# Settling two search limits between attention pairs, and one mask step per pair, in a sparse-attention decoder trunk

## The chip, the cores and the metric

The kernel runs on one core of one Trainium2 chip, as one launch. The metric is device time in microseconds (us). Engines: TensorE (PE, its weight loads PEld), VectorE (DVE), ScalarE (ACT), GpSimd (POOL), SyncE (SP).

## The reference

Two layers of a decoder trunk for a prompt of 1024 tokens and 8 x 4 sample tokens, model width 1024. Layer 0 has sparse attention, layer 1 a short gated convolution, each followed by a SwiGLU block. The part that matters here is the attention of the prompt:

```python
sc = indexer_scores(qib, wib, ki, valid[None])     # per query: a score for every key
_, sel = lax.top_k(sc, topk)                       # topk = 256; 129 of 516 for samples
return sparse_attend(qb, take_rows(k, sel), take_rows(v, sel), sel <= qpos[None, :, None])
```

All outputs are float32.

## The kernel before

**Selection instead of gathering.** Attention runs over all keys, with a mask that takes out those which are not in the top 256 of a query. The queries are cut into 8 tiles of 128 rows; tile i has 128(i+1) keys. Tiles 0 and 1 need only the causal mask. Tiles 2 to 7 and the samples (one block of 32 rows by 516 scores) are "entries", in the order 7, 6, 2, 5, 4, 3, samples. Their scores lie in `s_all` and `s_smp`.

**The search.** `dve_select` (L1558) finds each row's limit, the value of the 256th largest score, by setting the bits of a float one after another in 32 rounds, each with a count of the scores at or above a candidate. The DVE counts five entries. ACT counts the two longest, entries 0 and 1 (tiles 7 and 6, `NA = 2`), with a sign function between its projection work (L894). A sum of signs can't tell a tie exactly, so the limits of these two are settled exactly after the search, L1653 to L1661: per entry a select of what lies above the limit, a maximum, a reduction to the smallest, and a count with that as candidate; then three small operations for both. L1662 forms all seven limits. This happens on the DVE before `dve_att`. PE runs the rest of the projection (L589) beside search and settling.

**The attention.** 64 pairs n of heads (8 per tile, i = n // 8), each of two halves g. Each engine has its own loop over n:

- PE (`pe_att`): transposes of half 0 (L1846, and L1851 for key blocks from 4 on, from n = 32), values of pair n-1 (L1864), transposes of half 1, scores of pair n+3 (L1835), then up to two chunks of the next modulation matrix (L1877, pairs 0 to 25), whose weights stream through `wraw`.
- DVE (`dve_att`): the mask steps of loop n (`dve_masks_at`), copy of the second transposes of half 0 (L1937, from n = 32), reciprocal of pair n+1 (L1929), the low part of the output of pair n-1 (L1943), copy for half 1, and the minimum over scores plus mask for both halves of pair n+3 (L1922).
- ACT: copy of the first transposes, exponentials (L1966) of pair n+2, the high part of the output (L1978).
- POOL: after the reciprocal, normalises both halves of a pair (L2003).

The order of every engine's work is written out by hand, and an engine runs its instructions in that order. PE's transposes of a half wait until the ones before them have been copied out of their bank:

```python
if i >= 4:
    after(pe, evb, turned_b(n, g) - 1)
```

PE's scores of a pair wait for the minima of the pair before.

**The masks.** `dve_mask_step` (L1664) makes one entry's mask in six steps: 0 restore the sign and count what is above the limit (L1673, L1674), 1 the number of ties that may stay and where the ties are (L1676, L1677), 2 a running sum over the ties (L1679), 3 and 4 two combinations (L1681, L1683), 5 the mask in bf16 (L1685). Every step waits for its own result (`link`). There are 42 steps in all, in the order of tiles 2, 3, 4, 5, 6, 7, samples. `dve_masks_at` (L1693) gives loop n the steps from 3n // 2 to 3(n+1) // 2, one and two in turn, in loops 0 to 27. Their scratch `mscr` lies where from pair 32 on the probabilities lie. The reload of rows 6 and 7 of y (L1383, SP) waits for the seventh mask, as these rows hold the scores of tiles 6 and 7; behind it SP waits for the last minimum and reloads rows 4 and 5 (L1388).

Of the kernel before, what the change touches and what calls it, by code (L numbers as in the profile page):

```python
# [7 lines left out]
F32 = mybir.dt.float32  # L8
# [4 lines left out]
ALU = mybir.AluOpType  # L13
AX_X = mybir.AxisListType.X

P = 128
D = 1024
KT = D // P
SEQ = 1024
# [18 lines left out]
NEG = -3e38  # L38
# [96 lines left out]
for _m in range(N_OUT):  # L135
# [17 lines left out]
AREA = {"raw": WB, "ring": WB + 4096, "tA": WB + 8192, "sums": WB + 9248, "tB": WB + 10272, "t12": WB + 11328,  # L153
        "zs": WB + 11856, "y": WB + 12288, "half1": WB + 20736, "gap": WB + 35520, "half0": WB + 36656}
# [191 lines left out]
def program(nc, x_prompt, x_sample, c_prompt, c_sample, cache_k, cache_v, cache_kidx, state_conv, page_table,  # L346
# [12 lines left out]
    with ExitStack() as ctx:  # L359
        def sem(name):  # L360
            return ctx.enter_context(nc.semaphore(name))
# [6 lines left out]
        def place(at, *specs):  # L368

            with ExitStack() as inner:  # L370
                if at:
                    inner.enter_context(nc.sbuf_tensor(f"pad{next(pads)}", [P, at], F32))
                return [inner.enter_context(nc.sbuf_tensor(n, s, d)) for n, s, d in specs]

        def layout(*specs):
            return place(AREA["y"], *specs)
# [31 lines left out]
        th = (th0, th1)  # L408
# [35 lines left out]
            ("psgB", [P, 2, CH], F32), ("pafB", [P, 2, CH], F32), ("qcB", [P, 2, CH], F32), ("ktok", [P, 4, 256], F32),  # L444
            ("junkB", [P, 384], BF16))
        (_c, junkC) = layout(("_c", [P, A0 + 4416], F32), ("junkC", [P, LS], BF16))
        qst = qst_[:]
        ada_stage = qstage[:].rearrange("p (a x) t -> p a (x t)", a=4)[:, 2:4, :]
        cm = qstage[:].rearrange("p k t -> p (k t)")
# [60 lines left out]
        mask_rdy = sem("mask_rdy")  # L510
# [55 lines left out]
        def split_hi(act, seg, k, mm_free, per=0, it=None, cols=P):  # L566

            u = UP0[seg] + k
            slot, cnt = raw_count(seg, k, per, it)
            act.wait_ge(w_loaded[slot], cnt)  # L570
            if seg == "out":
                act.wait_ge(wq_loaded[slot], 16 * WQ_LOADS[slot] + 48 * out_loads(k))
            after(act, up_mm, mm_free)
            act.activation(uhi[:, u % WR, :, 0:cols], wraw[:, slot, :, 0:cols], ACT.Copy).then_inc(up_hi, 1)
# [304 lines left out]
        def act_ada_taken(act, sg):  # L879

            act.wait_ge(ada_turn, G0 + sg + 1)
            m = ADA0 + 8 * sg
            act.activation(mod[:, m:m + 8, :].rearrange("p (b j) c -> p b j c", j=2),
                           bank[ada_bank(sg)][:, 0:256].rearrange("p (j b c) -> p b j c", j=2, b=4)[:, :, :, 0:9], ACT.Copy)\
                .then_inc(ada_read, 1)
# [479 lines left out]
        BITF, BITI, WIR, HM, BS = 32, 64, 100, 104, 192  # L1365
        NA = 2
# [185 lines left out]
        def link(dve, ins):  # L1552

            ins.then_inc(sel, 1)
            nsel[0] += 1
            dve.wait_ge(sel, nsel[0])

        def dve_select(dve, entries):  # L1558


            E = len(entries)
            cnt, ge, kk, sig, th, cand, inc = range(7)
            held = {ge: 384, kk: 400, inc: 416}

            def v(j, a=0, b=E):

                return bank[5][:, held[j] + a:held[j] + b] if j in held else bv[:, BS + E * j + a:BS + E * j + b]
# [4 lines left out]
            one = lambda r, j: v(r, j, j + 1)  # L1572
# [54 lines left out]
            with dve.Fori(0, 32) as i:  # L1627
# [21 lines left out]
            tiny = 1.1754943508222875e-38  # L1649
            link(dve, dve.scalar_tensor_tensor(out=v(th, 0, NA), in0=v(th, 0, NA), scalar=tiny, in1=v(th, 0, NA),  # L1650
                                               op0=ALU.is_ge, op1=ALU.mult))
            for j in range(NA):
                s, rows, L, k = entries[j]  # L1653
                A = relu[:, j, 0:L]
                link(dve, dve.tensor_scalar(A, s, one(th, j), -NEG, ALU.is_le, ALU.mult))
                link(dve, dve.tensor_tensor(A, A, s, ALU.max))
                link(dve, dve.tensor_reduce(one(cand, j), A, AX_X, ALU.min))
                link(dve, dve.tensor_scalar(A, s, one(cand, j), 0.0, ALU.is_ge, ALU.add, accum_out=one(cnt, j)))
            link(dve, dve.tensor_tensor(v(ge, 0, NA), v(cnt, 0, NA), v(kk, 0, NA), ALU.is_ge))
            link(dve, dve.tensor_tensor(v(inc, 0, NA), v(ge, 0, NA), v(cand, 0, NA), ALU.mult))  # L1660
            link(dve, dve.tensor_tensor(v(th, 0, NA), v(th, 0, NA), v(inc, 0, NA), ALU.max))  # L1661
            link(dve, dve.tensor_tensor(v(cand), v(th), v(sig), ALU.mult))  # L1662

        def dve_mask_step(dve, entries, j, step):  # L1664

            E = len(entries)
            s, rows, L, k = entries[j]
            out = mask_s[0:rows, :] if j == 6 else mask_of((7, 6, 2, 5, 4, 3)[j])
            A, B = mscr[0:rows, 0, 0:L], mscr[0:rows, 1, 0:L]
            t = bv[0:rows, BS + 5 * E + j:BS + 5 * E + j + 1]  # L1670
            n = bv[0:rows, BS + j:BS + j + 1]
            if step == 0:
                link(dve, dve.tensor_scalar(s, s, bv[0:rows, BS + 3 * E + j:BS + 3 * E + j + 1], None, ALU.mult))  # L1673
                link(dve, dve.tensor_scalar(A, s, t, 0.0, ALU.is_gt, ALU.add, accum_out=n))  # L1674
            elif step == 1:
                link(dve, dve.tensor_scalar(n, n, -1.0, float(k), ALU.mult, ALU.add))  # L1676
                link(dve, dve.tensor_scalar(A, s, t, None, ALU.is_equal))  # L1677
            elif step == 2:
                link(dve, dve.tensor_tensor_scan(B, A, A, 0.0, ALU.add, ALU.max))  # L1679
            elif step == 3:  # L1680
                link(dve, dve.scalar_tensor_tensor(out=A, in0=B, scalar=n, in1=A, op0=ALU.is_le, op1=ALU.mult))  # L1681
            elif step == 4:
                link(dve, dve.scalar_tensor_tensor(out=B, in0=s, scalar=t, in1=A, op0=ALU.is_gt, op1=ALU.add))  # L1683
            else:
                dve.tensor_scalar(out, B, -1.0, -BIG, ALU.add, ALU.mult).then_inc(mask_rdy, 1)  # L1685
                nmask[0] += 1
                dve.wait_ge(mask_rdy, nmask[0])
# [4 lines left out]

        def dve_masks_at(dve, entries, n):  # L1693

            for x in range(3 * n // 2, 3 * (n + 1) // 2 if n < 28 else 0):
                dve_mask_step(dve, entries, (2, 5, 4, 3, 1, 0, 6)[x // 6], x % 6)


        def smp_turn_k(pe, b, a):
# [107 lines left out]
        def mask_of(i):  # L1807
            return cneg[:, P - P * i:2 * P] if i < 2 else masks[:, S_AT[i]:S_AT[i] + L_OF[i]]
# [76 lines left out]
        def act_pair_chunks(act, n):  # L1885

            for sg, at in LAST_PAIR.items():
                if n == at + 1:
                    act.wait_ge(ada_mm, ADA0 + 8 * sg + 8)
                    act.wait_ge(ada_turn, G0 + sg - 1)  # L1890
                    act.activation(ada_stage[:, sg % 2, :], bank[1 + 2 * (sg % 2)][:, 0:256], ACT.Copy).then_inc(ada_stg, 1)
                if n == at + 3:
                    act_ada_taken(act, sg)
# [67 lines left out]
        def act_exp(act, n, g):  # L1961
            i = n // 8
            act.wait_ge(p_min, 2 * n + g + 1)
            at = 2 * (n % NSLOT) + g
            p = prob(n, g)
            act.activation(p, p, ACT.Exp, bias=bv[:, MX + at:MX + at + 1], scale=-1.0,  # L1966
                           accum_out=bv[:, SM + at:SM + at + 1]).then_inc(p_exp, 1)

        def act_turned(act, n, g):
            w = min(n // 8 + 1, 4) * P  # L1970
            act.wait_ge(tpa_mm, turned(n, g))
            after(act, pv_mm, n - 1)
            act.activation(PT[:, n % 2, g, 0:w], bank[4][:, 0:w], ACT.Copy).then_inc(eva, 1)

        def act_out(act, n):
            i, t = divmod(n, 8)
            act.wait_ge(pv_mm, n + 1)
            act.activation(hhi[:, t, P * i:P * i + P], bank[6 + n % 2][:, 0:P], ACT.Copy).then_inc(o_hi, 1)  # L1978

        def act_att(act):  # L1980
            for n in range(LA - 1):
                for g in range(2):
                    act_exp(act, n, g)
            for n in range(NPAIR):
                for g in range(2):
                    act_turned(act, n, g)
                    if n + LA - 1 < NPAIR:
                        act_exp(act, n + LA - 1, g)
                    if n and g == 0:
                        act_out(act, n - 1)  # L1990
                act_pair_chunks(act, n)
                if n in (49, 52, 55, 58):
                    split_hi(act, "out", (n - 49) // 3, MM0["out"])
            act_out(act, NPAIR - 1)
# [1514 lines left out]
```

## Time and profile before

| what | value |
|---|---|
| runs (3) | median 2651.13 us, from 2643.75 to 2652.72 |
| profiled execution, its span | 2645.1 us, 51365 instructions; its time beside the span isn't listed |
| PE busy | 2503.9 us (95%) |
| DVE busy | 1797.7 us (68%) |
| ACT busy | 1127.1 us (43%) |
| POOL busy | 1286.0 us (49%) |
| search's end (last round's end to L1662) | about 373 to 383 us |
| attention | 382 to about 649 us |

The span is from the first to the last instruction on the core. A PE matmul's end is modelled, so a busy PE isn't PE at its peak. An entry such as [1.27 <-PE PS L1835] behind an instruction is the time its engine was idle before it, and what ended that idle time. "Loop n" means an engine's n-th pass through the pairs.

### The profile page before, as it was taken

What the parts mean: (1) busy time and instruction counts of PE and PEld (TensorE: products, weight loads), DVE (VectorE), ACT (ScalarE), POOL (GpSimd) and SP (SyncE); (2) the same over time, 40 slices, a digit from 0 to 9 for tenths busy, and PEclk for the clock granted to TensorE, in tenths of its full rate; (3) what the DMA queues carried; (4) which work ended last, traced back from release to release, by engine and by line L of the source; (5) the groups of instructions that cost most, each with busy time, mean ns of one, the idle gap of its engine ahead of it and who ended that gap; (6) DMA issues with size and microseconds to landing.
All of it is one profiled execution on the core that took longest, in us unless ns stands there. A gap on an engine that the chain in (4) does not pass through costs nothing.

```text
span 2645.1 us, 51365 instructions
## 1 busy us (share of the span) xinstructions
PE 2503.9 (95%) x20020; PEld 2304.4 (87%) x20020; DVE 1797.7 (68%) x3095; ACT 1127.1 (43%) x2070; POOL 1286.0 (49%) x973
## 2 busy tenths in 40 slices
PE   5979999999998999999999989999889999999999
PEld 4847864677898999999999989999889999999998
DVE  6388988665248666656667687767695665656775
ACT  5155656775135444444212363332454444442223
POOL 2403652443135656556544535545355656555444
PEclk8999999999899999999999999999999999999999
DMA  9205557202334444344985233328324434369731
GB/s 321 78 22 160 174 206 254 63 2 81 114 102 113 139 130 162 122 152 143 342 328 183 97 97 106 106 90 328 100 85 150 155 117 161 126 210 364 288 131 70
DMA packets 316388, 407.98 MB, mean 154 GB/s; under 512 B 40816, under 2 KB 227032, under 8 KB 313338
## 3 DMA queue, kind: packets, MB, share of 16 engines
q1 hardware_dynamic: 316154, 404.75, 45.7%
q8 instruction: 160, 2.62, 0.4%
q14 instruction: 74, 0.61, 0.1%
HBM read 284.85 MB, written 119.85 MB: 153 GB/s over the span
## 4 chain that ended last, share of the span: by engine, by line
PE 65%; DVE 15%; DMA 6%; issue 5%; POOL 4%; ACT 3%; SPq 2%; DVEq 0%; ACTq 0%; POOLq 0%
PE PS L589 9%; PE PS L2456 9%; PE PS L2458 9%; PE PS L2457 9%; PE PS L2500 5%; PE PS L2502 5%; PE PS L2503 5%; PE PS L1835 3%; PE PS L1864 2%; PE PS L1846 2%; DMA t_scratch<-stage 2%; POOL ring L2775 2%; DMA a_scratch<-stage 1%; DVE s_all L1532 1%; POOL stage L2788 1%
## 5 line engine op out<-in xcount | busy, mean ns | idle before, releaser
L2456 PE MATMUL PS<-th,ring 128*128 128x264 f32 x2800 | 802.7, 287 | 28.0 <-DVE y L2920 9.4
L2458 PE MATMUL PS<-th,ring 128*128 128x264 f32 x2800 | 798.7, 285 | 0.0
L2457 PE MATMUL PS<-th,ring 128*128 128x264 f32 x2800 | 797.9, 285 | 0.0
L2456 PEld LDWEIGHTS PS<-th,ring 128*128 128x128 f32 x2800 | 529.9, 189 | 35.4 <-issue 30.3
L2457 PEld LDWEIGHTS PS<-th,ring 128*128 128x128 f32 x2800 | 530.1, 189 | 0.0
L2458 PEld LDWEIGHTS PS<-th,ring 128*128 128x128 f32 x2800 | 530.1, 189 | 0.0
L2775 POOL TENSOR_TENSOR ring<-wraw,ring 128x512 fp32r<-128x512 f32 x232 | 339.5, 1468 | 359.9 <-ACT ring L2579 359.3
L2775 POOL TENSOR_TENSOR ring<-sums,ring 128x512 fp32r<-128x512 f32 x216 | 319.9, 1483 | 284.0 <-ACT ring L2579 283.8
L2500 PE MATMUL PS<-th,ring 128*128 128x264 f32 x1232 | 352.4, 286 | 13.6 <-DVE zs L3089 6.4
L2502 PE MATMUL PS<-th,ring 128*128 128x264 f32 x1232 | 351.2, 285 | 0.0
L2503 PE MATMUL PS<-th,ring 128*128 128x264 f32 x1232 | 350.7, 285 | 0.0
L3086 DVE SCALAR_TENSOR_TENSOR y<-PS,mod,y 128x528 f32<-128x528 f32 x308 | 234.7, 765 | 134.7 <-PE PS L2503 123.2
L2579 ACT ACTIVATE ring<-wraw 128x512 fp32r<-128x512 f32 x340 | 210.1, 625 | 258.7 <-PE PS L2503 163.0
L2920 DVE TENSOR_TENSOR y<-y,PS 128x528 f32<-128x528 f32 x150 | 104.8, 699 | 290.2 <-PE PS L2458 290.2
L2579 ACT ACTIVATE ring<-sums 128x512 fp32r<-128x512 f32 x216 | 135.7, 630 | 355.7 <-PE PS L2458 171.3
L2500 PEld LDWEIGHTS PS<-th,ring 128*128 128x128 f32 x1232 | 232.6, 189 | 14.9 <-issue 9.3
L2503 PEld LDWEIGHTS PS<-th,ring 128*128 128x128 f32 x1232 | 232.9, 189 | 0.0
L2502 PEld LDWEIGHTS PS<-th,ring 128*128 128x128 f32 x1232 | 232.6, 189 | 0.0
L2788 POOL TENSOR_TENSOR stage<-y,stage 128x528 fp32r<-128x528 f32 x110 | 178.6, 1624 | 68.9 <-ACT stage L2599 68.7
L589 PE MATMUL PS<-hhi,uhi 128*128 128x352 f32 (+1 forms) x552 | 189.7, 344 | 15.0 <-DVE hlo L1261 7.3
L2627 ACT ACTIVATE y<-PS 128x528 f32<-128x528 f32 x173 | 105.1, 608 | 183.9 <-PE PS L2458 182.9
L589 PE MATMUL PS<-hhi,ulo 128*128 128x352 f32 (+1 forms) x552 | 181.3, 328 | 0.0
(371 smaller groups left out, 5187.4 us busy)
## 6 DMA issues: line engine op xcount, KB each, us to landing
t_scratch<-stage SPq DMA_DIRECT2D x154, 528.0 KB, 3.4
th<-t_scratch SPq DMA_DIRECT2D x77, 1056.0 KB, 8.8
wraw<-in_ffn_w_gu_dram SPq DMA_DIRECT2D x96, 512.0 KB, 5.2
wraw<-in_ada_w_dram SPq DMA_DIRECT2D x80, 512.0 KB, 4.9
wraw<-in_ffn_w_down_dram SPq DMA_DIRECT2D x80, 256.0 KB, 6.0
wraw<-in_conv_w_in_dram SPq DMA_DIRECT2D x28, 512.0 KB, 5.2
y<-y_scratch SPq DMA_DIRECT2D x12, 1056.0 KB, 8.7
y_scratch<-y SPq DMA_DIRECT2D x6, 2112.0 KB, 8.2
```

Of the source, the lines that this page charges most:

```text
L589: last = pe.matmul(out, w(kt), x(kt), start=(n == 0), stop=(n == 3 * count - 1))
L2456: pe.matmul(out, hi, x[:, TH, k, :], start=(k == 0 and i in (1, 2, 5)), stop=False, skip_group_check=True)
L2457: pe.matmul(out, hi, x[:, TL, k, :], start=False, stop=False, skip_group_check=True)
L2458: last = pe.matmul(out, lo, x[:, TH, k, :], start=False, stop=(k == 3), skip_group_check=True)
L2500: pe.matmul(out, hi, x[:, TH, 2 * k + s, :], start=(k == 0 and i in (1, 2, 5)), stop=False, skip_group_check=True)
L2502: pe.matmul(out, hi, x[:, TL, 2 * k + s, :], start=False, stop=False, skip_group_check=True)
L2503: last = pe.matmul(out, lo, x[:, TH, 2 * k + s, :], start=False, stop=(k == 1), skip_group_check=True)
L2579: act.activation(slot_of(p)[:, RH, :], split_source(p), ACT.Copy).then_inc(w_hi, 1)
L2627: act.activation(out, result(r, it.groups), ACT.Silu if it.kind == "g" and pos == 6 else ACT.Copy).then_inc(rd_a, 1)
L2775: pool.tensor_tensor(w[:, RL, :], split_source(p), w[:, RH, :].bitcast(F32), ALU.subtract).then_inc(w_lop, 1)
L2788: pool.tensor_tensor(lo.rearrange("p (s n) -> p s n", s=2), token_part(v, i), hi.rearrange("p (s n) -> p s n", s=2), ALU.subtract).then_in ...
L3086: ins = dve.scalar_tensor_tensor(out=out, in0=result(r, BOTH), scalar=gate_of(f, m)[:, 0:1], in1=out, op0=ALU.mult, op1=ALU.add)
```

## The change

Three edits. First, the settling of entries 0 and 1 leaves `dve_select`. It becomes `dve_settle_step`, four steps per entry, the last of them with four operations on one column; in its place one copy takes the wanted counts out of a PSUM bank which the attention uses later. Second, `dve_masks_at` gives each loop exactly one step, 50 in all: tiles 2 to 5 in loops 0 to 23, tile 6 with its settling in 24 to 33, tile 7 with its settling in 34 to 43, the samples in 44 to 49. Third, the scratch of the steps lies in the second half of `uhi`, split weights that are free until the output projection's weights come, and ACT waits in pair 55 for the seventh mask.

```diff
--- before.py
+++ after.py
@@ -444,6 +444,7 @@
             ("psgB", [P, 2, CH], F32), ("pafB", [P, 2, CH], F32), ("qcB", [P, 2, CH], F32), ("ktok", [P, 4, 256], F32),
             ("junkB", [P, 384], BF16))
         (_c, junkC) = layout(("_c", [P, A0 + 4416], F32), ("junkC", [P, LS], BF16))
+        (mscr,) = place(AREA["ring"] + 2 * KT * P, ("mscr2", [P, 2, SEQ], F32))
         qst = qst_[:]
         ada_stage = qstage[:].rearrange("p (a x) t -> p a (x t)", a=4)[:, 2:4, :]
         cm = qstage[:].rearrange("p k t -> p (k t)")
@@ -1649,17 +1650,30 @@
             tiny = 1.1754943508222875e-38
             link(dve, dve.scalar_tensor_tensor(out=v(th, 0, NA), in0=v(th, 0, NA), scalar=tiny, in1=v(th, 0, NA),
                                                op0=ALU.is_ge, op1=ALU.mult))
-            for j in range(NA):
-                s, rows, L, k = entries[j]
-                A = relu[:, j, 0:L]
-                link(dve, dve.tensor_scalar(A, s, one(th, j), -NEG, ALU.is_le, ALU.mult))
+            link(dve, dve.tensor_copy(bv[:, BS + E * kk:BS + E * kk + NA], v(kk, 0, NA)))
+            link(dve, dve.tensor_tensor(v(cand), v(th), v(sig), ALU.mult))
+
+        def dve_settle_step(dve, entries, j, step):
+
+            s, rows, L, k = entries[j]
+            A, B = mscr[0:rows, 0, 0:L], mscr[0:rows, 1, 0:L]
+            cnt, ge, kk, sig, th, cand, inc = (bv[0:rows, BS + 7 * x + j:BS + 7 * x + j + 1] for x in range(7))
+            if step == 0:
+                link(dve, dve.tensor_scalar(A, s, th, -NEG, ALU.is_le, ALU.mult))
+            elif step == 1:
                 link(dve, dve.tensor_tensor(A, A, s, ALU.max))
-                link(dve, dve.tensor_reduce(one(cand, j), A, AX_X, ALU.min))
-                link(dve, dve.tensor_scalar(A, s, one(cand, j), 0.0, ALU.is_ge, ALU.add, accum_out=one(cnt, j)))
-            link(dve, dve.tensor_tensor(v(ge, 0, NA), v(cnt, 0, NA), v(kk, 0, NA), ALU.is_ge))
-            link(dve, dve.tensor_tensor(v(inc, 0, NA), v(ge, 0, NA), v(cand, 0, NA), ALU.mult))
-            link(dve, dve.tensor_tensor(v(th, 0, NA), v(th, 0, NA), v(inc, 0, NA), ALU.max))
-            link(dve, dve.tensor_tensor(v(cand), v(th), v(sig), ALU.mult))
+            elif step == 2:
+                link(dve, dve.tensor_reduce(cand, A, AX_X, ALU.min))
+            else:
+                link(dve, dve.tensor_scalar(B, s, cand, 0.0, ALU.is_ge, ALU.add, accum_out=cnt))
+                link(dve, dve.tensor_tensor(ge, cnt, kk, ALU.is_ge))
+                link(dve, dve.tensor_tensor(inc, ge, cand, ALU.mult))
+                link(dve, dve.tensor_tensor(th, th, inc, ALU.max))
+                link(dve, dve.tensor_tensor(cand, th, sig, ALU.mult))
+
+        def mask_steps(j):
+
+            return [(j, step) for step in range(-4 if j < NA else 0, 6)]
 
         def dve_mask_step(dve, entries, j, step):
 
@@ -1692,8 +1706,13 @@
 
         def dve_masks_at(dve, entries, n):
 
-            for x in range(3 * n // 2, 3 * (n + 1) // 2 if n < 28 else 0):
-                dve_mask_step(dve, entries, (2, 5, 4, 3, 1, 0, 6)[x // 6], x % 6)
+            steps = [x for j in (2, 5, 4, 3, 1, 0, 6) for x in mask_steps(j)]
+            if n < len(steps):
+                j, step = steps[n]
+                if step < 0:
+                    dve_settle_step(dve, entries, j, step + 4)
+                else:
+                    dve_mask_step(dve, entries, j, step)
 
 
         def smp_turn_k(pe, b, a):
@@ -1989,6 +2008,8 @@
                     if n and g == 0:
                         act_out(act, n - 1)
                 act_pair_chunks(act, n)
+                if n == 55:
+                    act.wait_ge(mask_rdy, 7)
                 if n in (49, 52, 55, 58):
                     split_hi(act, "out", (n - 49) // 3, MM0["out"])
             act_out(act, NPAIR - 1)
```

## Rows read from the trace of the kernel before

**Rows 1.** Windows: length, busy PE, PEld, DVE, ACT, POOL, clock, DMA share, GB/s

```profile
160.00:180.00 20.00, 14.62 (x64) 5.51 (x64) 18.26 (x17) 14.79 (x17) 0.00 (x0) 1.00 0.00 0
383.00:388.00 5.00, 1.63 (x10) 1.00 (x10) 3.14 (x18) 2.77 (x12) 2.58 (x6) 0.86 1.07 375
388.00:397.00 9.00, 8.80 (x57) 3.59 (x56) 3.85 (x16) 3.35 (x16) 1.71 (x5) 0.51 0.88 329
550.00:590.00 40.00, 40.00 (x379) 27.96 (x379) 26.79 (x63) 30.07 (x57) 19.28 (x18) 1.00 0.01 2
```

**Rows 2.** Timeline of DVE at the search's end: start us, us, engine, line, operation

```profile
373.33 0.75 DVE L1655 TENSOR_SCALAR relu<-s_all,bv 128x1024 f32<-128x1024 f32 x1
...
376.63 1.28 DVE L1658 TENSOR_SCALAR_CACHE_REDUCE relu<-s_all,bv 128x1024 f32<-128x1024 f32 x1
...
382.11 0.17 DVE L1659 TENSOR_TENSOR PS<-bv,PS 128x2 f32<-128x2 f32 x1
...
382.70 0.72 DVE L1662 TENSOR_TENSOR bv<-bv 128x7 f32<-128x7 f32 x1
383.46 0.29 DVE L1922 CUSTOM_DVE_ANT_0 PbS<-PS,cneg 128x128 f32<-128x128 f32 x1
```

**Rows 3.** Timeline of PE where the attention starts, idle before in brackets

```profile
382.25 0.49 PE L1835 MATMUL PS<-kT,hhi 64*128 64x128 f32 x4 [0.54 <-ACT mod L883]
384.03 0.49 PE L1835 MATMUL PS<-kT,hhi 64*128 64x128 f32 x4 [1.28 <-DVE bv L1922]
...
390.26 1.08 PE L1877 MATMUL PS<-wraw,cT 128*32 128x256 f32 x8 [0.20 <-DMA wraw<-in_ada_w_dram]
```

**Rows 4.** Timeline of PE, two waits beside the masks' scans

```profile
442.84 0.55 PE L1846 MATMUL PS<-ident,PbS 128*128 128x128 f32 x3 [0.50 <-POOL PbS L2003]
...
457.63 0.55 PE L1846 MATMUL PS<-ident,PbS 128*128 128x128 f32 x3 [0.94 <-POOL PbS L2003]
```

**Rows 5.** Groups by line and form, DVE, 426 to 480 us: count, busy us, mean ns, idle

```profile
L1679 DVE TENSOR_TENSOR_SCAN mscr<-mscr 128x1024 f32<-128x1024 f32 x1 | 2.3, 2291 | 0.0
L1679 DVE TENSOR_TENSOR_SCAN mscr<-mscr 128x896 f32<-128x896 f32 x1 | 2.0, 2025 | 0.0
...
L1674 DVE TENSOR_SCALAR_CACHE_REDUCE mscr<-s_all,bv 128x1024 f32<-128x1024 f32 x1 | 1.3, 1279 | 0.0
...
L1679 DVE TENSOR_TENSOR_SCAN mscr<-mscr 32x516 f32<-32x516 f32 x1 | 1.2, 1221 | 0.0
...
L1677 DVE TENSOR_SCALAR mscr<-s_all,bv 128x1024 f32<-128x1024 f32 x1 | 0.8, 754 | 0.0
...
L1685 DVE TENSOR_SCALAR masks<-mscr 128x1024 bf16<-128x1024 f32 x1 | 0.7, 694 | 0.0
```

**Rows 6.** Timeline of DVE in loop 47

```profile
559.77 0.15 DVE L1929 RECIPROCAL bv<-bv 128x2 f32<-128x2 f32 x1
...
562.18 1.09 DVE L1922 CUSTOM_DVE_ANT_0 Pb<-PS,masks 128x896 f32<-128x896 f32 x1 [1.27 <-PE PS L1835]
```

**Rows 7.** Timeline of PE in loop 47

```profile
560.07 0.38 PE L1851 MATMUL PS<-ident,Pb 128*128 128x128 f32 x2
```

**Rows 8.** Timeline of DVE, POOL and PE in loop 30

```profile
488.09 0.16 DVE L1929 RECIPROCAL bv<-bv 128x2 f32<-128x2 f32 x1
...
488.35 1.36 POOL L2003 TENSOR_SCALAR PbS<-PbS,bv 128x512 f32<-128x512 f32 x2 [2.39 <-DVE bv L1929]
...
489.98 0.66 PE L1846 MATMUL PS<-ident,PbS 128*128 128x128 f32 x4
```

**Rows 9.** Timeline of POOL beside the first settling instructions

```profile
374.51 1.63 POOL L1100 TENSOR_TENSOR qcB<-psgB,ropeC 128x352 f32<-128x352 f32 x1 [1.24 <-ACT psgB L999]
376.11 0.94 POOL L1107 TENSOR_TENSOR pafB<-pafB,ropeS 128x352 f32<-128x352 f32 x1
```

**Rows 10.** Timeline of SP: issues of the transfers that bring y back

```profile
478.80 0.34 SPq L1383 DMA_DIRECT2D y<-y_scratch  x1
...
635.84 0.33 SPq L1388 DMA_DIRECT2D y<-y_scratch  x1
```

## The prediction

> **What bounds the kernel now.** I read the page first: TensorE (PE) is busy for 2503.9 of 2645.1 us, so a microsecond counts only where it makes PE wait. Then I cut the attention (382 to 648 us, 64 pairs) into windows. From 460 us on PE is busy in every microsecond, as in the stretch of 40 us shown, while VectorE (DVE) is busy for 26.79 of 40 [rows 1]. So the late pairs are bound by PE, and the question for each DVE instruction put there is whether PE waits for it in that pair. Third, the timelines around the end of the search show who is late when the attention starts. Last, the timelines pair by pair show where PE waits for masks today and how much room a late pair has.
>
> **The search's end: 9.4 us of DVE work go, worth nothing.** The removed block runs from 373.33 to 382.70 us [rows 2]. One copy of about 0.2 us comes in its place (the small operation of 0.17 us there, plus its gap). But PE is in the projection until 382.25, and what it waits for there is ScalarE [rows 3]. The DVE's first minimum could start with the first scores, at about 382.8 instead of 383.46: 0.66 us earlier. PE's wait of 1.28 us at 384.03 would shrink by that. Then PE comes to the modulation chunk at 390.26, which it meets with 0.20 us of waiting for a weight transfer, issued before the attention began [rows 3]. PE arrives earlier and waits longer there. I book 0 for the start; the bounds are 0 and the 0.66.
>
> **Early pairs: one step a loop instead of 1.5, worth 1.7 us.** Before, the steps of a loop come in twos in every other loop, and the scan then follows another step. PE waits for POOL's normalisation, which waits for the DVE's reciprocal, which stands behind the steps: 0.94 us at 457.63, 0.50 at 442.84 [rows 4], and a third wait of the same kind of 0.23 us at 429.4. In the worst of these loops 3.30 us of steps (0.97 and 2.33, priced below) led to 0.94 us of wait, so 2.36 us were covered there. After, no loop up to 26 has more than 2 us, so all three waits go: -1.68 us. Loops 27 to 49 had no waits that the removal of their steps could give back.
>
> **Late pairs: steps now stand where PE has no slack.** The order after is: tiles 2 to 5 in loops 0 to 23, tile 6 settled in 24 to 27 and masked in 28 to 33, tile 7 settled in 34 to 37 and masked in 38 to 43, the samples in 44 to 49. A step's length is duration plus gaps of 0.03 and, where it counts, 0.1 for the accumulator read. For tile 7 [rows 5]: step 0 two instructions (0.75 + 1.28), 2.11; step 1 0.97; the scan 2.33; steps 3 and 4 1.32 each; the last 0.73. Settling at 1024 columns [rows 2]: 0.78, 1.26 for each of the maximum and the minimum, and the count 1.32 plus four tiny operations of 0.20 each, 2.12. Tile 6 has the same at 896 columns (scan 2.06, settling's last 1.99), the samples' scan is 1.26 [rows 5].
>
> In loops 32 to 49 the step stands between the two minima and the copy of transposed probabilities (L1937) that PE needs for its second half of transposes (L1851) before it can issue the next scores. In loop 47 the copy is over at 559.77, and PE takes it at 560.07 [rows 6, 7]: 0.30 us, 0.25 with 0.05 for the signal. What a step has beyond that delays PE, then the scores, then the next minima; PE catches nothing up, since it has no idle time. The DVE's wait of 1.27 us before the next minimum [rows 6] lies after that link and doesn't help. I read the other 17 loops likewise: 0.37 in loop 32, 0.58 in 33 to 37, 0.32 in 38 and 39, 0.29 in 40, 0.51 in 41 to 45, 0.24, 0.25, 0.22 and 0.44 in 46 to 49.
>
> Step less cover: loop 32 0.81, 33 0.08, 34 0.20, 35 and 36 0.68 each, 37 1.54, 38 1.79, 39 0.65, 40 (the scan) 2.04, 41 and 42 0.81 each, 43 0.22, 44 0.79, 45 0.17, 46 1.02, 47 0.52, 48 0.56, 49 0.01. Sum **13.4 us**.
>
> In loops 27 to 31 no copy is needed yet; the link is reciprocal, normalisation, transposes. In loop 30 the reciprocal starts at 488.09, POOL's two operations take 1.36 from 488.35, the first is over at about 489.04, and PE comes at 489.98 [rows 8]: 0.94, net 0.88. Tile 6's scan of 2.06 there costs 1.18. Likewise loop 27 0.78, 28 0.69, 29 nothing, 31 0.42. Sum **3.1 us**.
>
> The step and POOL's normalisation don't overlap: POOL is done before the minima end in these pairs. Where the two engines do overlap, a POOL operation that usually takes 0.94 us took 1.63 beside the settling's first instructions [rows 9]. The Trainium skill, GPSIMD Engine Reference, section 1 (Specifications), says that POOL shares its memory interfaces with the DVE and is slowed by DVE instructions with two SBUF inputs; the steps are of that kind. Were every normalisation of the five loops 27 to 31 stretched by that 0.7 us, the sum would be 3.5 us more; I take 0, because of the order in time.
>
> What else moves: the reload of two rows of y waits for the seventh mask and so goes from 478.8 us to pair 50. Nothing uses it before the output projection, and the transfer queued behind it was issued only at 635.84 [rows 10]. ScalarE's new wait in pair 55 is for masks finished by loop 49, so it is free. The mask scratch in another place costs nothing: the steps have the same shapes. Both lean on the masks being done six pairs earlier.
>
> **Sum.** -1.7 + 3.1 + 13.4 = +14.8 us. The profiled execution would go from 2645.1 to 2659.9. Its span is 6.0 below the median of the runs (2651.1, from 2643.8 to 2652.7); on the median it makes 2665.9, +0.56%. A measurement of this kernel can tell about 0.3%, 8 us, from no change. Bounds: if my covers are off by 0.2 us in each of 22 loops, 4.4 either way, and the medians scatter by some 4 us.
>
> **Rival 1, not slower: the late idle time hides the steps.** DVE is idle for some 1.4 us in each late loop, mostly in the wait before the minimum [rows 6]. If PE could run ahead over that wait (if the link through the copy were looser than I read it), only the excess of long steps would count: loops 27, 30, 37, 38 and 40, about 3.6 us, net +1.9, 2653.0. It decides at the place between the second minimum and L1851. For it: DVE is busy for only two thirds of the stretch [rows 1]. Against: the idle time lies behind the link. Chance 0.12.
>
> **Rival 2, slower still: PE's clock.** With waits of 1.5 to 2.0 us in loops 37, 38 and 40, the granted clock could fall. It did after PE was busy for 1.63 us of the 5 from 383 to 388: it was 0.51 from 388 to 397, so nearly all of it at 1.2 GHz rather than 2.4 [rows 1]. One such fall takes half of 9 us, 4.5, for +19.3, 2670.4; two +23.8, 2674.9. Against: from 160 to 180 us PE was busy for 14.62 of 20 at clock 1.00 [rows 1], and the worst late loop, 2.04 us of wait in 6.4, is 68% busy. The Trainium skill, TensorE: Matmul & The Clock Gate, Part 1, says that the gate halves the clock after idle stretches; by it a fall needs long idleness, which a late loop hasn't. Chance 0.08.
>
> **Rival 3: the start gains.** If the earlier minima keep the clock up from 388 to 397, up to 4.5 us come back, net +10.3, 2661.4. Against: PE would still be idle for most of 383 to 388, and it waits for the transfer of 390.26. Chance 0.04. What is left, 0.03, is for something faster that I don't see.
>
> **How the numbers follow.** Forecast 0.73, its own range 2658 to 2674. The range reaches down to rival 1 and up to rival 2: 2653 to 2675. Slower by over 0.3%: nearly all of the forecast, rival 2 and most of rival 3, 0.80. Within: rival 1 and the forecast's lower edge, 0.17. Faster 0.03.
>
> **What would show it.** In the profile after: PE waits before L1851 with the DVE's L1937 as releaser in loops 32 to 49, longest in loop 40 (about 2 us); the waits at scans of tiles 4 to 7 before 460 us gone; attention longer by 14 to 15 us between first scores and the last values; the first scores at the same time as before. I am wrong if the late pairs keep their periods (rival 1), if matmuls lengthen there (rival 2), or if the time up to pair 5 shrinks.

## The result and the profile after

The changed kernel takes 2662.77 us (median of 6, from 2659.58 to 2671.47), the kernel before 2651.93 (median of 6 beside it). The ratio is 1.0054, with a 95% interval from 1.0034 to 1.0074: slower by half a per cent. The forecast was 2665.9 us and +0.56%.

The page of the changed kernel, its span and its busy times:

```profile
span 2660.7 us, 51376 instructions
...
PE 2510.1 (94%) x20020; PEld 2307.4 (87%) x20020; DVE 1799.3 (68%) x3101; ACT 1126.6 (42%) x2070; POOL 1288.2 (48%) x973
```

The span is 15.6 us longer than before's and PE's busy time 6.2, so most of it is waiting. As PE starts late in one execution and early in another by some microseconds, I compare from landmarks inside each execution: the start of the first scores (PE's first L1835, L1854 in the changed kernel), and the start of DVE's minimum of a pair, whose number is the loop's plus 3.

| kernel, one profiled execution each | first minimum after first scores | minimum of pair 29 after first scores | from there to the minimum of pair 63 |
|---|---|---|---|
| before | 1.21 | 94.06 | 157.07 |
| changed | 0.63 | 91.67 | 175.89 |
| settle_out | 0.63 | 98.37 | 157.08 |
| settle_out_again | 0.63 | 93.10 | 157.08 |
| steps_alone | 1.21 | 93.02 | 167.17 |
| behind_copies | 0.63 | 94.46 | 161.54 |
| packed_early | 0.63 | 92.43 | 159.90 |
| packed_behind | 0.63 | 102.41 | 159.92 |
| steps_fitted | 1.21 | 94.16 | 158.43 |
| scan_twice | 0.63 | 91.70 | 178.94 |

The last column repeats to 0.01 us where nothing in it is changed (before and the two looks at settle_out), so a tenth there means something. The column before it doesn't: it holds the stretch in which the granted clock is low (below). What lies outside the two columns shows no cost of the change: up to the first scores the changed kernel's execution took 2.7 us less than before's, and the rest behind the minimum of pair 63 took 2013.6 against 2011.7 us, inside the 2009.9 to 2014.9 of the ten executions. The delayed reload of two rows of y doesn't show in it; it was issued in loop 50, as forecast:

```profile
583.28 0.34 SPq L1384 DMA_DIRECT2D y<-y_scratch  x1
```

**The start.** Timelines of PE and of DVE where the attention starts, changed kernel, answering to [rows 2, 3]:

```profile
379.57 0.49 PE L1854 MATMUL PS<-kT,hhi 64*128 64x128 f32 x4 [0.54 <-ACT mod L884]
380.77 0.49 PE L1854 MATMUL PS<-kT,hhi 64*128 64x128 f32 x4 [0.71 <-DVE bv L1941]
```

```profile
380.20 0.29 DVE L1941 CUSTOM_DVE_ANT_0 PbS<-PS,cneg 128x128 f32<-128x128 f32 x1 [9.18 <-PE PS L1854]
```

PE still comes to the first scores when ScalarE lets it. DVE, which before was 0.66 us late for them, has now been idle for 9.18 us: nearly the whole of the settling that was removed. PE's wait went from 1.28 to 0.71 us. That the first scores start at 379.57 here and at 382.25 before isn't the settling's doing: from POOL's operation that starts at 343.19 us before (L1100) to the first scores it is 39.06 us in all ten executions, with the settling behind the search or without.

**The late pairs.** PE's waits in the attention, by the instruction that waits and its releaser (us in total, times, longest):

```profile
PE PS L1870 <- DVE PT L1956: 11.1, 12, 2.0
PE PS L1865 <- POOL PbS L2024: 2.9, 3, 1.2
```

The first row has no counterpart before. Since ends of matmuls are modelled and short waits aren't listed, it holds less than the periods of the loops do (a period is the time from the minimum of one loop to that of the next). Loop 40, with tile 7's scan, on DVE and then PE:

```profile
532.39 2.29 DVE L1693 TENSOR_TENSOR_SCAN mscr<-mscr 128x1024 f32<-128x1024 f32 x1
534.71 0.42 DVE L1956 COPY PT<-PS 128x256 f32<-128x256 f32 x1
535.05 0.16 DVE L1948 RECIPROCAL bv<-bv 128x2 f32<-128x2 f32 x1
```

```profile
535.19 0.44 PE L1870 MATMUL PS<-ident,Pb 128*128 128x128 f32 x2 [1.96 <-DVE PT L1956]
...
540.71 0.44 PE L1870 MATMUL PS<-ident,Pb 128*128 128x128 f32 x2 [0.74 <-DVE PT L1956]
```

The minima end, the scan takes 2.29 us, only then comes the copy, and PE has stood for 1.96 us when its transposes start. In loop 47 before, the copy was over 0.3 us ahead of PE [rows 6, 7]. From pair 29 to 63 the changed kernel takes 18.8 us more.

### The profile page after: what moved, and what is told of

The parts are those of the page before. It is cut to its first block, busy times and chain, and to the rows that moved or that the text cites. A ratio compares the mean times of both kernels' runs of the same rounds, so it can differ in the third digit from the quotient of the medians.

```text
span 2660.7 us, 51376 instructions
## 1 busy us (share of the span) xinstructions
PE 2510.1 (94%) x20020; PEld 2307.4 (87%) x20020; DVE 1799.3 (68%) x3101; ACT 1126.6 (42%) x2070; POOL 1288.2 (48%) x973
## 4 chain that ended last, share of the span: by engine, by line
PE 64%; DVE 17%; DMA 6%; issue 5%; POOL 3%; ACT 3%; SPq 2%; DVEq 0%; ACTq 0%; POOLq 0%
PE PS L590 9%; PE PS L2477 9%; PE PS L2479 9%; PE PS L2478 9%; PE PS L2521 4%; PE PS L2523 4%; PE PS L2524 4%; PE PS L1854 3%; PE PS L1865 2%; PE PS L1883 2%; DMA a_scratch<-stage 1%; DVE s_all L1533 1%; DMA t_scratch<-stage 1%; POOL ring L2796 1%; DVE th L3050 1%
```

## The experiments

**Settling left out (settle_out).** In the kernel before; the limits of tiles 7 and 6 stay those of the search by signs.

```diff
-            for j in range(NA):
-                s, rows, L, k = entries[j]
...
-            link(dve, dve.tensor_tensor(v(th, 0, NA), v(th, 0, NA), v(inc, 0, NA), ALU.max))
             link(dve, dve.tensor_tensor(v(cand), v(th), v(sig), ALU.mult))
```

> The kernel before with the settling of tiles 7 and 6 left out (their limits stay those of the search, nothing else changes). Theory: the 9.4 us of VectorE work at the search's end are behind a projection that keeps TensorE busy until the first scores, so the first minimum comes about 0.6 us earlier after the first scores and the time stays within 1 us of the kernel before. Rival (the settling is on the path): 9 us faster, first scores 9 us earlier.

Ratio to before 0.9993 (0.9980 to 1.0006). The first minimum came 0.58 us earlier, no more. The interval reaches from a gain of 5 us to a loss of 2, and the rival's 9 us (0.34%) lie outside; by the landmarks, 9.4 us of DVE work behind the search are worth 0.6. The expectation of at most 1 us is finer than the interval, and only the landmarks bear it out. Yet loops 3 to 6 took 4 us more in that execution. Windows of it: length, busy PE, PEld, DVE, ACT, POOL, granted clock, DMA share, GB/s.

```profile
380.00:384.00 4.00, 1.66 (x10) 0.93 (x8) 2.20 (x13) 2.04 (x11) 1.92 (x5) 0.62 1.07 374
384.00:408.00 24.00, 23.30 (x141) 9.65 (x141) 12.13 (x48) 9.64 (x45) 4.65 (x13) 0.50 0.75 257
408.00:412.00 4.00, 3.91 (x41) 1.82 (x40) 3.15 (x12) 2.67 (x13) 0.86 (x2) 0.97 0.92 296
```

> The same kernel as the one with the settling left out, looked at once more. There the granted clock after the first scores stayed at half for some 24 us, and loops 3 to 6 took 4 us more than before, though no edit touches them. If that is a matter of the execution, this look shows another length of it, between the 8 us of before and 24, and loops 3 to 6 differ from the last look by a microsecond or more; if it belongs to the edit, it shows the same 24 us and 4 us.

The second look at the same kernel:

```profile
384.00:388.00 4.00, 1.84 (x10) 0.87 (x6) 2.16 (x14) 1.56 (x8) 1.53 (x4) 0.66 1.06 389
388.00:392.00 4.00, 3.56 (x24) 1.10 (x24) 1.66 (x7) 0.91 (x4) 0.72 (x2) 0.50 1.01 393
392.00:396.00 4.00, 4.00 (x29) 1.83 (x30) 1.49 (x7) 1.58 (x8) 0.72 (x2) 0.56 0.71 240
396.00:400.00 4.00, 3.89 (x43) 1.84 (x43) 3.73 (x16) 2.38 (x12) 0.72 (x2) 1.00 0.96 320
```

Worked out from the means of these windows, the clock was low for some 27 us in the first look and for some 10 in the second; loops 3 to 6 lost 4 us in the first and nothing in the second (here the minimum of pair 29 came 1.0 us earlier than before). So how long the clock stays low there differs between executions, and 2 to 5 us of the first 30 are no verdict on any edit.

**The schedule alone (steps_alone).** Settling stays behind the search; the 42 mask steps go one per loop.

```diff
-            for x in range(3 * n // 2, 3 * (n + 1) // 2 if n < 28 else 0):
+            for x in range(n, min(n + 1, 42)):
```

(With the scratch in `uhi` and ACT's wait, as in the change.)

> The kernel before with its settling kept behind the search and the 42 mask steps one per loop, in loops 0 to 41 (scratch in the place that the change uses). Theory: only the loop in which a step stands counts. Steps in loops 26 to 41 less their covers (those of the prediction, 0.14 less from loop 32 on, as the changed kernel's trace shows) make 9.6 us, the early waits give back 1.7: the stretch from first scores to the last minimum is about 8 us longer than before. Rival (it is the settling amid the pairs that costs, mask steps are hidden): no more than 2 us longer.

To the last minimum it is 9.1 us longer than before: 10.1 in the late column, 1.0 given back before it. No settling stands amid its pairs, so the mask steps cost by themselves. The last four loops with a step (38 to 41) added 1.08, 0.61, 0.63 and 0.09 us, where the covers of the changed kernel gave 1.08, 0.59, 0.63 and 0.08. Part of the 1.1 us above the expected 8 is a fall of the clock behind the wait at tile 7's scan, which stands in loop 32 here:

```profile
499.32 0.33 PE L1852 MATMUL PS<-ident,Pb 128*128 128x128 f32 x1 [1.89 <-DVE PT L1938]
```

```profile
497.00:499.00 2.00, 0.43 (x4) 0.20 (x2) 1.97 (x2) 1.73 (x6) 0.00 (x0) 1.00 0.00 0
...
501.00:503.00 2.00, 2.00 (x15) 1.67 (x15) 1.95 (x5) 0.89 (x2) 0.00 (x1) 0.50 0.00 0
```

Loops 32 and 33 added 2.20 and 1.48 us, 0.7 more in sum than the same covers give.

**The step behind the copies (behind_copies).** The same instructions in the same loops, at another place in each.

```diff
-                dve_masks_at(dve, entries, n)
                 dve_turned(dve, n, 0)
...
                 dve_turned(dve, n, 1)
+                dve_masks_at(dve, entries, n)
                 if n + LA < NPAIR:
                     dve_min(dve, n + LA)
```

> The changed kernel with one edit: the step of a loop stands behind both copies of transposes, right before the minimum, instead of ahead of the first copy. Same instructions, same loops. Theory (the link minimum, step, copy, TensorE's transposes costs the time): the step now falls into VectorE's idle 1.0 to 1.27 us before the minimum, and only what is over about 1.4 us counts: the late pairs lose 3 to 5 us instead of 18.8, so 12 to 16 us faster than the changed kernel and within 3 us of the kernel before. Rival (VectorE is simply too busy in late pairs, wherever the step stands, or the moved steps slow other engines): the same as the changed kernel within 4 us.

Late column 161.54 against 175.89: 14.3 us shorter, 4.5 over before, inside what was expected for the late pairs. The whole isn't: up to the last minimum it is 4.9 us over before and 11.6 under the changed kernel, where at most 3 and at least 12 were expected. The early column, 94.46, is 2.8 over the changed kernel's; the clock was low for 20 us at its start, which alone can be the reason, and loops 7 to 25 took 0.7 less than in the changed kernel. The time by the runs is 1.0022 (1.0003 to 1.0041), between the two kernels. Loop 40 on DVE and on PE:

```profile
529.28 0.42 DVE L1956 COPY PT<-PS 128x256 f32<-128x256 f32 x1
...
530.28 0.42 DVE L1956 COPY PT<-PS 128x256 f32<-128x256 f32 x1 [0.20 <-PE PS L1870]
530.62 2.28 DVE L1693 TENSOR_TENSOR_SCAN mscr<-mscr 128x1024 f32<-128x1024 f32 x1
532.94 0.96 DVE L1941 CUSTOM_DVE_ANT_0 Pb<-PS,masks 128x768 f32<-128x768 f32 x1
```

```profile
529.86 0.38 PE L1870 MATMUL PS<-ident,Pb 128*128 128x128 f32 x2
...
532.16 0.38 PE L1870 MATMUL PS<-ident,Pb 128*128 128x128 f32 x2
```

The same scan now runs from 530.62, after both copies and while PE makes scores, and the minimum follows when it ends. PE's transposes wait for nothing in this loop. It costs 1.1 us instead of 2.2, because a scan of 2.28 is longer than the idle time; the excess comes back as a wait of 0.58 us for the first copy of the next loop. This is the run that separates "DVE is too busy" from "the step stands in the wrong place": the link was the cause.

The moved steps do slow another engine. Normalisations by POOL in this run, in loops 35, 36 and 40, and then the one of loop 40 in the changed kernel:

```profile
508.01 2.54 POOL L2024 TENSOR_SCALAR Pb<-Pb,bv 128x640 f32<-128x640 f32 x2 [2.53 <-DVE bv L1948]
511.86 1.57 POOL L2024 TENSOR_SCALAR Pb<-Pb,bv 128x640 f32<-128x640 f32 x2 [1.32 <-DVE bv L1948]
...
529.86 3.75 POOL L2024 TENSOR_SCALAR Pb<-Pb,bv 128x768 f32<-128x768 f32 x2 [1.97 <-DVE bv L1948]
```

```profile
535.30 1.78 POOL L2024 TENSOR_SCALAR Pb<-Pb,bv 128x768 f32<-128x768 f32 x2 [4.70 <-DVE bv L1948]
```

In loop 40 the scan runs beside them and they take 3.75 us for 1.78; beside the maximum of loop 35 they take 2.54 for 1.57, beside the reduction of loop 36 the usual 1.57. No wait of PE for POOL is listed in these pairs, so this cost nothing that shows.

**The scan twice (scan_twice).** The changed kernel, scan of tile 7 repeated.

```diff
-                link(dve, dve.tensor_tensor_scan(B, A, A, 0.0, ALU.add, ALU.max))
+                for _ in range(2 if j == 0 else 1):
+                    link(dve, dve.tensor_tensor_scan(B, A, A, 0.0, ALU.add, ALU.max))
```

> The changed kernel with the scan of tile 7 (loop 40) done twice, same result. Theory (from loop 32 on TensorE catches nothing up, every further microsecond of a step is a microsecond of the end): the period that holds loop 40 grows by 2.33 us, or by up to 3 more if the longer wait also brings the granted clock down there, and the rest stays. Rival (idle time further on absorbs it): less than 1 us by the last minimum.

The period that holds loop 40 grew by 3.85 us, and all periods after it are the changed kernel's to 0.01: nothing is caught up. Of the 3.85, 2.33 are the scan. The windows show the rest:

```profile
535.00:537.00 2.00, 0.00 (x0) 0.00 (x0) 1.97 (x2) 0.73 (x2) 0.00 (x0) 1.00 0.00 0
537.00:539.00 2.00, 0.54 (x2) 0.29 (x2) 1.63 (x4) 0.00 (x0) 0.43 (x1) 0.81 0.00 0
539.00:541.00 2.00, 2.00 (x7) 0.90 (x8) 0.42 (x1) 0.00 (x0) 1.35 (x2) 0.50 0.01 4
541.00:543.00 2.00, 2.00 (x18) 1.28 (x16) 1.06 (x3) 0.47 (x1) 0.00 (x0) 0.83 0.00 0
```

PE is idle for the whole of 535 to 537, in a wait of 4.28 us that ends at 538.46, and from about 538 on the granted clock is at its lower level for some 3 us, which makes the next scores about 1.5 us longer.

**The steps packed early (packed_early).** The changed kernel with its 50 steps in loops 0 to 31, up to 2.36 us in each.

```diff
-            if n < len(steps):
-                j, step = steps[n]
+            ends = (2, 5, 7, 9, 12, 14, 15, 17, 19, 20, 21, 23, 25, 26, 27, 28, 29, 30, 31, 32, 34, ...)
+            for j, step in steps[(ends[n - 1] if n else 0):ends[n]] if n < len(ends) else ():
```

> The changed kernel (settling amid the pairs, step ahead of the copies) with its 50 steps packed into loops 0 to 31, in their order, as many into a loop as make 2.36 us. Theory: what costs in the change is steps in loops 27 to 49, not the settling's being amid the pairs. Loops 26 to 31 lose 4 us, loops from 32 on nothing, so from the minimum of pair 29 to the last it is 12 to 16 us shorter than in the changed kernel and 3 to 5 longer than before; the short loops 3 to 8 may lose 1 to 3. Rival (settling is dear wherever it stands in the attention): at least 9 us slower than before.

Late column 2.8 us over before, just under the 3 to 5 expected, and 16.0 under the changed kernel; to the last minimum 1.2 us over before. The ratio to before is 0.9994 (0.9978 to 1.0010). So settling amid the pairs is harmless if it stands in early pairs; the loss is a matter of which loops hold the steps. Loops 32 and on have the periods of before to 0.01.

**Packed and behind the copies (packed_behind).** Both edits together.

> As the last one, and with the steps behind the copies, right before the minimum. Theory: the late pairs then lose less than 1.5 us against before, and all in all the kernel is within 3 us of the kernel before: about as good as the old placement, no better, since TensorE waits for VectorE for less than 3 us in the attention before.

This missed. It is slower, 1.0028 (1.0013 to 1.0044), with 10.0 us lost ahead of pair 29 against packed_early, and late it gained nothing (159.92, 2.9 over before where less than 1.5 was expected). PE's waits in it, and the timeline at loop 8:

```profile
PE PS L1853 <- DVE bv L1940: 10.4, 16, 1.3
```

```profile
418.20 0.29 DVE L1961 TENSOR_TENSOR hlo<-PS,hhi 128x128 fp32r<-128x128 f32 x1 [1.88 <-ACT hhi L1996]
...
419.58 1.01 DVE L1688 TENSOR_SCALAR_CACHE_REDUCE mscr<-s_all,bv 128x768 f32<-128x768 f32 x1
...
420.64 0.42 DVE L1940 CUSTOM_DVE_ANT_0 PbS<-PS,cneg 128x256 f32<-128x256 f32 x1
...
421.47 0.70 PE L1853 MATMUL PS<-kT,hhi 64*128 64x256 f32 x4 [0.86 <-DVE bv L1940]
```

In the early pairs there is no copy to be late for. What stands behind the step is the minimum, and PE's next scores (L1853) wait for it: 0.86 us here, 10.4 in 16 waits. These 10.4 aren't the 10.0: 1.4 of them, the first two waits, stand in packed_early too, and 3.2 come behind pair 29. The ten waits between make 5.8, and packed_early has 1.8 of waits for POOL in their place, so they account for 4.0. DVE had been idle for 1.88 us before the steps, waiting for ScalarE's part of the output, and then did two of them while the finished scores lay there.

The clock took a large part of the rest. Behind waits of 0.47, 0.68 and 1.27 us in loops 3 to 5 it fell again:

```profile
401.00:405.00 4.00, 2.55 (x23) 1.08 (x21) 3.45 (x10) 1.69 (x8) 0.72 (x2) 1.00 0.96 286
405.00:407.00 2.00, 1.32 (x16) 0.80 (x20) 1.51 (x8) 1.48 (x7) 0.72 (x2) 0.93 0.60 225
407.00:417.00 10.00, 9.99 (x60) 3.77 (x51) 7.78 (x24) 3.51 (x15) 2.25 (x6) 0.50 0.57 168
```

Loops 6 to 8 took 3.6 us more than in packed_early, which has clock 1.00 there. So with two or three steps to a loop the place ahead of everything is the better one in early pairs, and behind the copies in late ones; with one step a loop the place makes no such difference in early pairs (behind_copies, loops 7 to 25). I had carried the late pairs' rule to pairs where another wait binds.

**The old settling, steps fitted by length (steps_fitted).**

```diff
-            for x in range(3 * n // 2, 3 * (n + 1) // 2 if n < 28 else 0):
+            ends = (1, 2, 3, 5, 6, 7, 8, 9, 12, 14, 15, 17, 19, 20, 21, 23, 24, 25, 26, 27, 28, 30, ...)
+            for x in range(ends[n - 1] if n else 0, ends[n]) if n < len(ends) else ():
```

> The kernel before with its settling behind the search and its 42 steps spread over loops 0 to 29 by length: up to 1.45 us in loops 0 to 7, up to 2.36 after. Theory: the waits of 0.94, 0.50 and 0.23 us at scans go, about 0.9 us come in loops 28 and 29, so the attention is 0 to 2 us shorter than before, which timing can't tell from nothing. Rival (more is hidden in the DVE's early work): over 5 us faster.

Ratio 0.9997 (0.9982 to 1.0012): nothing that timing can tell. In the profiled execution the attention was 1.5 us longer, not shorter; loops 3 and 4 lost 2.6 of it at low clock, and loops 27 to 29 lost 1.4, while the scans' waits went as expected. No version here is faster than the kernel before by what timing can tell.

## Why the prediction held, and where it was off

**The settling's removal, booked at 0.** Shown by settle_out, and by DVE's idle 9.18 us in the changed kernel. The earlier minimum came as computed (0.58 for 0.66).

**The early waits, -1.7.** The waits at scans are gone. The early stretch as a whole can't be weighed to a microsecond: from first scores to pair 29 the changed kernel gained 2.4 us (0.58 of it at the start), steps_alone 1.0, and the low clock there varies by more. Its later part can: in loops 13 to 25, which hold the three waits and lie behind the low clock, the changed kernel took 2.0 us less than before, steps_alone and packed_early 1.9, scan_twice 1.4. Sign and size are as forecast.

**Loops 32 to 49, +13.4.** Measured 16.8. The mechanism is right loop by loop, and one term is mis-sized: nearly every loop came out 0.14 us above its forecast (loop 37 1.66 for 1.54, 40 2.18 for 2.04, 46 1.16 for 1.02). I had read the copy as over when the DVE's next instruction started, and taken 0.05 us from there to PE's start. In loop 40 that instruction, the reciprocal, starts at 535.05, while the copy's own row ends at 535.13, and PE's transposes start at 535.19, 0.14 us after the reciprocal; and two transposes that start after a wait take 0.44 us where they took 0.38 [rows 7]. Together that is 0.15 more than I took. Eighteen loops at 0.14 make 2.5 us, and a fall of the clock, next, makes the rest.

**Rival 2, a fall of the clock, happened once, small.** Loop 38 took 2.63 us for 1.79 forecast. Windows of the changed kernel around it:

```profile
519.00:523.00 4.00, 2.35 (x29) 1.77 (x27) 3.93 (x9) 3.19 (x7) 0.00 (x0) 1.00 0.00 0
523.00:525.00 2.00, 1.93 (x9) 0.98 (x9) 0.57 (x4) 0.00 (x0) 1.57 (x2) 0.76 0.00 0
525.00:527.00 2.00, 2.00 (x11) 1.15 (x9) 1.38 (x3) 0.32 (x1) 0.00 (x0) 0.50 0.00 0
527.00:529.00 2.00, 2.00 (x25) 1.69 (x23) 1.88 (x7) 1.47 (x4) 0.19 (x1) 0.88 0.00 0
```

Long waits stand in loops 37 and 38, one after the other, and behind them the clock was at its lower level (1.2 instead of 2.4 GHz) for some 3 us. scan_twice, where it didn't fall there, has 1.94 in that loop, the forecast plus 0.15. With 0.07 more in loop 39 the fall thus cost 0.8 us; I had priced it at 4.5, from the stretch of 9 us at the start. The chance of 0.08 was too low: I compared with a mean over 20 us [rows 1], while the row of 4 us ahead of this fall has PE busy for 2.35. Nor do the waits alone decide it, as scan_twice has the same ones in loops 37 and 38. The Trainium skill (TensorE: Matmul & The Clock Gate, Part 1) has the clock halved after idleness. The direction agrees; what I had inferred from it, that a fall needs long idleness, did not hold, as PE's longest wait ahead of this fall was 1.72 us. The measurement decides.

**Loops 27 to 31, +3.1.** Measured 2.0: 0.20, 0.53, 0.13, 0.34 and 0.84. The link through POOL and its price were right for a step that no other loss comes just ahead of: loop 27's step, priced at 0.78, shows as 0.73 in the periods of loops 27 and 28, and loop 30's scan, priced at 1.18, as 1.18 in those of 30 and 31. In steps_alone loop 30 holds a step of 2.11, less the cover of 0.88 that makes 1.23, and the same two periods grew by 1.22. What failed is the adding up, by 1.0 us: of loop 28's 0.69 only 0.13 came, of loop 31's 0.42 nothing. I had priced each loop by itself. But most of a step's delay reaches PE one period later, and by then the next step is under way: loop 28's had started 0.53 us, loop 31's 0.84 us ahead of the delay before it. 0.69 less 0.53 leaves 0.16, 0.42 less 0.84 nothing, which is what was measured. This is worked out from the periods; no run tests it. packed_early lost 2.8 there for a forecast of 4.

**The sum.** For the attention +14.8 was forecast, and +16.4 measured: early -2.4, late +18.8. The late term came out 3.4 us above its forecast (the copy's end and the transposes 2.5, the fall of the clock 0.8), the POOL term 1.0 below, and these partly cancel. The prediction's own mark, an attention longer by 14 to 15 us, was thus passed by 1.4. By the runs +0.54%, where +0.56% was said; that they agree so closely is luck, as the interval is 0.34 to 0.74%.

**Rival 1** (late idle time hides the steps) is false for where the steps stand. behind_copies shows that the idle time is usable, just not from there: late loss 4.5 us, near the 3.6 that this rival was priced at.

**Rival 3** (the start gains through the clock): the clock was low for about 10 us in the changed kernel's execution and for as long before (a mean of 0.51 over 384 to 394 and over 387 to 397); no gain.

**POOL slowed by DVE**, booked at 0 because the two follow each other in time, held for the change: normalisations took 1.36 us in loops 27 to 31 and 1.57 in loops 37 and 38, all as before. The slowing itself is real. The Trainium skill (GPSIMD Engine Reference, section 1) names contention with DVE instructions that have two SBUF inputs, and the trace agrees: in behind_copies the second normalisation of a loop took 2.87 us for 0.91 beside the scan and 1.76 for 0.80 beside the maximum, both of two inputs, and its usual 0.80 beside the reduction and the count. A smaller stretch stood beside a step with one large input too (1.23 for 0.80, loop 38). And POOL's operation that took 1.63 us beside the settling's first instructions [rows 9] takes 0.93 in the changed kernel, where DVE is idle then:

```profile
371.83 0.93 POOL L1101 TENSOR_TENSOR qcB<-psgB,ropeC 128x352 f32<-128x352 f32 x1 [1.23 <-ACT psgB L1000]
```

## What to carry to other kernels

Idle time of an engine is no room for work until you know behind which wait it lies: put the filler right behind the last thing that the bounding engine needs, and price each slot by the gap at that link, not by the idle share. The right slot can be another one in another stage, as here between early pairs with several steps to a loop (scores wait for the minimum) and late ones (transposes wait for the copy). Work that is taken off an engine ahead of a point where another engine arrives later anyway is worth nothing, and whatever it is moved to must be freer than that.

## What the runs showed of the hardware that I had not expected

The same kernel, looked at twice, had TensorE's clock at its lower level for some 27 us and for some 10 after the same kind of idle stretch. That alone moved loops 3 to 6 by 4 us, more than most edits here. Later in the attention it fell in four of the ten executions: for about 3 us after PE was busy for 2.35 of 4 us (changed kernel), after it was busy for 0.43 of 2 us (steps_alone) and after 4.28 us of full idleness (scan_twice), at a cost of 0.8, 0.7 and 1.5 us; and for 10 us after PE was busy for 3.87 of 6 us (packed_behind). The waits of the changed kernel's fall stand in scan_twice too, without one.

The masks' scan on DVE, which has two SBUF inputs, made a POOL normalisation beside it three times as long (2.87 us for 0.91), while the scan itself kept its length (2.28 us).

Against that, DVE and PE timing away from such stretches repeats to 0.01 us a pair between executions, which makes sums of waits per loop worth doing.
